# The second mixer's gate slabs: sigmoids one slab later, sums behind the softmax and behind the differential norm

### What does this kernel compute?

```python
def _mixer(h, ...):
    z = h @ w_in
    dq, dk, dv, cq, ckv, kr, gl = split(z)          # gl: 2048 gate columns
    o_a = _diff_attention(dq, dk, dv, ...)          # 8 heads, two softmaxes each, then
                                                    # _rmsnorm(o, subln_g) * (1 - lam_init)
    o_b = _mla(cq, ckv, kr, ...)                    # 8 heads, one softmax each
    g_a, g_b = split(sigmoid(gl + b_gate))
    return (g_a * (o_a @ w_branch_diff) + g_b * (o_b @ w_branch_mla)) @ w_out
```

### What was edited?

ScalarE's `g2(0)` moves from ahead of the last differential head pair's copies to behind the square, `g2(1)` from there to behind the second MLA softmax, and `g2(2)` behind the root. VectorE reads only the first bank of slabs 1 and 2 between row maxima and the scaling of the softmax weights, the other three behind it; it reads all four banks of slab 3 behind the norm.

```diff
@@ act_mixer2
-            g2(0)
             diff_out(3)
             act_softmax(act, l, "mla", 0, 12 * l + 8)
             for a in range(4):
                 drained(act, ("do", l, a))
             act.activation(QD, OA, ACT.Square).then_inc(named("oa_stages"), 1)
-            g2(1)
+            g2(0)
             mla_out(0)
             act_softmax(act, l, "mla", 1, 12 * l + 10)
-            g2(2)
+            g2(1)
             mla_out(1)
             act.wait_ge(named("oa_stages"), 4 * l + 2)
             act.activation(QD, QD, ACT.Sqrt).then_inc(named("oa_stages"), 1)
+            g2(2)
             g2(3)
@@ dve_mixer2
-            mla_weights(0, lambda: gate(1, 0, 1))
-            gate(1, 2, 3)
+            mla_weights(0, lambda: gate(1, 0))
+            gate(1, 1, 2, 3)
             mla_turned(0)
-            mla_weights(1, lambda: gate(2, 0, 1))
-            gate(2, 2, 3)
+            mla_weights(1, lambda: gate(2, 0))
+            gate(2, 1, 2, 3)
...
             mla_turned(1)
-            gate(3, 0, 1)
             dve.wait_ge(named("oa_stages"), 4 * l + 3)
             ch.step(v.reciprocal(QD, QD))
...
             v.tensor_scalar(OA, OA, col(f"subln{l}"), 1.0 - init, ALU.mult, ALU.mult).then_inc(named("oa_stages"), 1)
-            gate(3, 2, 3)
+            gate(3, 0, 1, 2, 3)
```

### What does the profiler show before the change?

One profiled execution on the slowest core, in us unless ns is written; L12 is line 12 of the kernel. 1 busy time (PEld: TensorE's weight loads), 2 busy tenths in 40 slices (PEclk: granted clock), 3 DMA queues, 4 the chain that ended last, 5 costly groups with the idle time before them and its releaser, 6 DMA issues.

```text
span 2603.1 us, 74060 instructions
## 1 busy us (share of the span) xinstructions
PE 2518.7 (97%) x33806; PEld 2146.4 (82%) x33806; DVE 1002.7 (39%) x1856; ACT 365.6 (14%) x842; POOL 130.6 (5%) x114
## 2 busy tenths in 40 slices
PE   8999999999999999999999999999999999999998
PEld 8966778887698577876994778769999998999997
DVE  5663464633477734444666235440000001000002
ACT  1001241210100023401000234120000001000000
POOL 0000000000100001400000014010000000000000
PEclk9999999999999999999999999999999999999999
DMA  6445242013444542345435323579999999999996
GB/s 260 148 144 196 105 146 110 4 59 130 146 170 150 194 166 82 130 166 209 164 114 197 140 104 129 232 259 368 426 427 426 426 426 401 426 427 426 426 425 256
DMA packets 58054, 607.72 MB, mean 233 GB/s; under 512 B 7365, under 2 KB 7493, under 8 KB 12353
## 3 DMA queue, kind: packets, MB, share of 16 engines
q1 hardware_dynamic: 52272, 587.74, 56.7%
q0 software_dynamic: 5648, 18.04, 2.1%
HBM read 599.66 MB, written 6.09 MB: 233 GB/s over the span
## 4 chain that ended last, share of the span: by engine, by line
PE 90%; DVE 4%; DMA 3%; ACT 2%; issue 1%; SPq 0%; DVEq 0%; ACTq 0%
PE bank L2804 19%; PE bank L314 16%; PE bank L470 16%; PE bank L2817 10%; PE bank L497 7%; PE bank L324 5%; PE bank L1676 3%; PE bank L1798 3%; DMA slot<-in_experts 3%; PE bank L1244 2%; PE bank L1662 1%; DVE arena L2517 1%; PE bank L972 1%; PE bank L2736 1%; PE bank L1267 1%
## 5 line engine op out<-in xcount | busy, mean ns | idle before, releaser
L2804 PE MATMUL bank<-arena,slot 128*64 128x84 f32 x14336 | 540.9, 236 | 12.9 <-issue 7.3
L2804 PEld LDWEIGHTS bank<-arena,slot 128*64 128x64 f32 x14336 | 527.4, 137 | 19.2 <-issue 17.2
L314 PE MATMUL bank<-h_cm,slot 128*128 128x256 f32 x1472 | 324.1, 381 | 0.4 <-ACT h_cm L361 0.2
L314 PEld LDWEIGHTS bank<-h_cm,slot 128*128 128x128 f32 x1472 | 280.1, 191 | 44.4 <-issue 6.5
L3003 DVE TENSOR_TENSOR ff<-ff,bank 128x168 f32<-128x168 f32 x112 | 36.9, 330 | 638.8 <-PE bank L2804 634.6
L2817 PE MATMUL bank<-ff,arena 128*64 128x84 f32 x5376 | 212.8, 238 | 7.6 <-issue 7.2
L2817 PEld LDWEIGHTS bank<-ff,arena 128*64 128x64 f32 x5376 | 202.0, 138 | 13.4 <-issue 13.4
L470 PE MATMUL bank<-arena 128*128 128x128 f32 x1584 | 187.8, 275 | 1.1 <-DVE arena L560 1.1
L470 PEld LDWEIGHTS bank<-arena 128*128 128x128 f32 x1584 | 182.2, 192 | 1.3 <-DVE arena L560 1.3
L314 PE MATMUL bank<-arena,slot 128*128 128x256 f32 x608 | 133.3, 380 | 2.3 <-DVE arena L2520 2.3
L470 PEld LDWEIGHTS bank<-h_cm,slot 128*128 128x128 f32 x1056 | 123.1, 195 | 10.2 <-issue 10.2
(11 more groups left out here) (474 smaller groups left out, 2899.6 us busy)
## 6 DMA issues: line engine op xcount, KB each, us to landing
slot<-in_experts SPq DMA_DIRECT2D x112, 2048.0 KB, 16.1
arena<-in_experts SPq DMA_DIRECT2D x84, 1024.0 KB, 11.8
slot<-in_ffn SPq DMA_DIRECT2D x22, 2048.0 KB, 8.3
x_tm<-in_experts SPq DMA_DIRECT2D x28, 1024.0 KB, 11.6
slot<-in_ffn SPq DMA_DIRECT2D x22, 1024.0 KB, 4.9
slot<-in_dense SPq DMA_DIRECT2D x11, 2048.0 KB, 7.8
slot<-in_dqk SPq DMA_DIRECT2D x8, 2048.0 KB, 7.7
slot<-in_g SPq DMA_DIRECT2D x8, 2048.0 KB, 7.7
```

Source lines behind the costliest of these rows:

```text
L314: ins = pe.matmul(ps[0:m, j * S:(j + 1) * S], w[:, k * width + c0:k * width + c0 + m], rhs[:, k, :], start=k == 0, stop=k == ks - 1)
L2804: ins = pe.matmul(bank[64 * c:64 * c + 64, m * PLACES:(m + 1) * PLACES], weights[:, c0:c0 + 64], CURRENT[:, k, :], start=k == 0, stop=k == ...
```

### What were the times without the change?

| what | before |
|---|---|
| time, median of 3 runs | 2605.68 us (2603.1 to 2606.06) |
| the profiled execution's own time | 2605.08 us |
| its span | 2603.1 us |
| granted TensorE clock, mean | 0.993 |
| busy: PE, DVE, ACT, POOL | 2518.7, 1002.7, 365.6, 130.6 us |
| chain that ended last: PE, DVE, ACT | 90%, 4%, 2% |

### Did it help?

About level: a run takes 0.29% more time than it did.

The changed kernel takes 2610.82 us (median of 9 runs, 2609.91 to 2613.92); the kernel before, run beside it, 2604.07 us. The ratio is 1.0029, with a 95% interval of 1.0020 to 1.0038: slower, by some 5 to 10 us. The profiled execution took 2612.38 us, its span is 2610.2 us, 7.1 us longer than before.

A forecast was written before the change was run, and what follows sets the result against it. The prediction took TensorE to bound the second mixer; 8.7 us lost behind the held bank less 7.0 us of early waits gained gave +1.7 us, so 2607.4 us, in a range of 2601.5 to 2613.0 us.

The forecast's parts named there:

- The early waits would go: Second mixer: TensorE's waits behind ScalarE's copies and VectorE's softmax scaling vanish, 7.0 us gained over the two layers.
- The norm would not start sooner against TensorE: Differential norm in the second mixer: neither deferred sigmoids nor moved sums were ahead of it, so no earlier start.
- The fourth MLA branch product would wait for the slab's first bank: Second mixer: bank released at about 1124.75, differential branch 4.35 us later, 8.7 us over two layers.
- The fourth then takes 3.5 us: Fourth MLA branch product, after its bank's release: takes 3.5 us, so the differential branch starts near 1128.25 instead of 1123.88.
- 8.7 - 7.0 = +1.7 us: Both layers: loss behind the bank less early waits gained, handed through by the rest of the kernel to 2607.4 us.
- The way to 2614.4 us: Early waits only move to other TensorE products, so the whole 8.7 us stand; no separate chance given.
- the likeliest case: Whole kernel: time within 0.2% of the kernel before, at 2607.4 us; chance 0.70.
- slower by over 0.2%: Whole kernel: changed kernel slower than the kernel before by more than 0.2%; chance 0.20.

The follow-up runs named there:

- the late move alone: Kernel before, with only the first two sums of the last slab moved behind the norm, sigmoids and other sums left in place: 2620.32 us, ratio 1.0053.

### Why was the prediction right in its waits and wrong in its sum?

The kernel became slower, 2610.82 against 2604.07 us, because TensorE waits 5.4 us in each layer for a PSUM bank that VectorE now frees only behind the differential norm, and because this wait lets TensorE's clock fall to half for the products behind it. With the sums of the last gate slab's first two banks put back ahead of the norm, and the rest of the change kept, the kernel took 2599.61 us, 0.28% less than the kernel before (0.17% to 0.39%), which took 2606.11 us beside it. With the late move alone, and none of the rest, it took 2620.32 us, 0.53% more.

- **The early waits would go: right, a little undersized.** The prediction counted 7.0 us of TensorE's waits behind ScalarE's copies and VectorE's softmax scaling. All of them are gone, and by the starts of TensorE's products the two layers win 3.88 and 4.20 us, 8.1 us in all. A wait costs slightly more than the idle time that the waits' view shows: where 0.80 us of idleness were listed, the product behind it came 0.97 us later, since without a wait it starts 0.17 us ahead of the listed end of the one before it. Whether ScalarE's sigmoids or VectorE's sums bring more of it was not tried apart.
- **The norm would not start sooner against TensorE: right.** ScalarE again idles 8.02 us until TensorE's last softmax product before it takes the root, although a slab's sigmoids have moved out from in front of it, and VectorE's reciprocal starts 1.50 us ahead of the first MLA branch product as before.
- **The fourth MLA branch product would wait for the slab's first bank: right, to about a tenth of a microsecond.** The wait is 5.41 us a layer in place of 1.18 us; with TensorE's clock held up through it, it costs 4.23 us a layer more than before, where 4.35 were forecast. With the first bank alone read ahead of the norm, and three still behind it, the fourth product no longer waits, the next one waits 2.05 us, and the kernel takes 2601.05 us, 0.19% less than before (0.09% to 0.28%).
- **"The fourth then takes 3.5 us", and all behind it as before: wrong, the step that failed.** That was the pace at full clock. After 5.4 us of idleness the granted clock was 0.50, 1.2 GHz, and stayed there for over 4 us of products; the fourth MLA product and the differential branch behind it (144 rows of the trace) took 33.55 and 33.98 us. With the same wait filled by products whose results are thrown away, the clock stayed at 1.00 and these products took 31.35 us in both layers. The term that was missing is 2.20 + 2.62 = 4.8 us, over half the size of the added wait; over all six such waits on record, in three kernels, it ran from 2.20 to 3.01 us a layer. The Trainium skill, page "TensorE: Matmul & The Clock Gate", section "Part 1: The HAM clock gate", says that the default state is throttled and that activity releases it; by that rule a long wait is paid once as idleness and once more behind it, and the trace agrees, with 0.50 behind the wait and 1.00 where it was filled.
- **The sum.** Forecast: 8.7 - 7.0 = +1.7 us. Measured in the two mixers: 8.5 + 4.8 - 8.1 = +5.2 us. The profiled spans differ by 7.1 us; of the other 1.9 us, 0.5 lie ahead of the first mixer's changed stretch, 0.5 between the two, 0.9 behind the second, in stretches that the change doesn't touch, and aren't explained; the nine runs of the changed kernel alone differ by 4.0 us. The medians differ by 6.75 us, with an interval of about 5 to 10 us. The time lies in the stated range, helped by the undersized gain, which took back 1.1 us of the missing 4.8. But the likeliest case, no change that counts, did not come about (0.29% slower, with an interval of 0.20% to 0.38%); slower by over 0.2% had been given a chance of 0.2, which was too little for a forecast that left TensorE idle for 5.4 us and priced only the idleness.
- **The way to 2614.4 us**, that the early waits only move on to other products, did not happen; the whole extra loss stands behind the bank.

### What carries over to other kernels?

Work that is put off still holds the PSUM bank that it reads: before it is put behind a long operation, here a reciprocal of 12.95 us, count on from the bank's fill, here eight fills, and see which product takes it next. Where TensorE will wait for several microseconds, price the wait twice, as idle time and as the products behind it at half clock; here 8.5 us of new waits carried 4.8 us of slow products with them. The better version of this change moves only what no later fill waits for: with the first two banks' sums left ahead of the norm it gained 0.28%.

### What did the runs show of the hardware that was not expected?

- A wait need not be long for the clock to fall. With TensorE idle for 2.05 us at the same place in both layers, the clock stayed at 1.00 behind one and fell to 0.50 behind the other, where it cost 29.55 us in place of 27.86 for the same 128 rows; a wait of 1.2 us there left it at 1.00.
- Twelve added products, 24 matmul rows beside 33806, cost the kernel over 20 us in a stage that they don't touch: TensorE's unexplained idle time in the expert stage rose from 6.9 to 28.3 us with them in the mixers and to 29.8 us with them at the kernel's start, and the queue that loads instructions moved 131 packets in place of 104, both times. The Trainium skill, page "Runtime: NRT & Kernel Launch", section "Instruction fetch mechanics", says that a taken branch to a page outside the resident window forces a fetch before execution goes on; the additional packets agree with that, and no run here shows the branch. A kernel to which instructions are added should be timed against a control with the same number added elsewhere.
- GpSimd's sums of the next slab's weights and VectorE's scaling of the softmax weights took longer where they overlapped. In the first layer the second scaling took 2.40 us before, when GpSimd was nearly done, and 5.60 us after, beside three of GpSimd's sums, the last of which took 3.16 us in place of 2.36. The Trainium skill, page "SBUF — State Buffer", section "SBUF: two separate sides", says that the two engines share a pair of ports, which one operation holds to its end; the times agree, and no run here parts the two engines. TensorE didn't wait for it here.
